# Differential attention groups: the sums leave PSUM in one copy, and the two maps are combined from SBUF

### Which function is being tuned?

```python
s = jnp.einsum('bqhtd,bkhtd->bthqk', qb, k).astype(jnp.float32)
allowed = k_chunk[None, :] <= qc[:, None]
p = jax.nn.softmax(jnp.where(allowed, s, NEG_INF), axis=-1)
a = p[:, 0] - lam * p[:, 1]
return jnp.einsum('bhqk,bkhe->bqhe', a.astype(v.dtype), v)
...
return rms_norm(o, subln_g) * (1.0 - lambda_init)
```

### What was edited?

VectorE first copies the 2 x 258 sums of a group from the PSUM pair to a new SBUF tile `osum`, float32, and releases the pair with that copy. It waits for the copy, and the reciprocal, the two scalings and the two multiply-adds read `osum` in place of PSUM. A new semaphore, `s_yb`, counts the combined groups: it guards `osum` against the next copy, and GpSimd waits on it before it squares, where it waited on the release of the pair. `osum` lies in SBUF bytes that the angle tables of the rotary step used earlier.

```diff
+        at(m_sp + 12288)
+        osum = f32(516).rearrange("p (t n) -> p t n", t=2)
...
+        s_yb = sem("diff_heads")
...
+        combined = {key: n + 1 for n, key in enumerate(group_of(m) for m in range(N_DIFF) if closes(m))}
...
-                    emptied(e, ("do", g, 3))
+                    e.wait_ge(s_yb, combined["do", g, 3])
...
-                step(e.reciprocal(rz, ov[:, :, 0:258].rearrange("p t (q e) -> p t q e", q=2)[:, :, :, 128]))
+                if combined["do", g, h] > 1:
+                    e.wait_ge(s_yb, combined["do", g, h] - 1)
+                empties(e.tensor_copy(osum, ov[:, :, 0:258]), ("do", g, h))
+                emptied(e, ("do", g, h))
+                step(e.reciprocal(rz, osum.rearrange("p t (q e) -> p t q e", q=2)[:, :, :, 128]))
                 ordered()
                 step(e.tensor_scalar(rzn, rz[:, 1, :], neglam, None, ALU.mult))
                 for q in range(2):
-                    step(e.tensor_scalar(y[:, q, h, :], ov[:, 0, q * 129:q * 129 + 128], rz[:, 0, q:q + 1], None, ALU.mult))
+                    step(e.tensor_scalar(y[:, q, h, :], osum[:, 0, q * 129:q * 129 + 128], rz[:, 0, q:q + 1], None, ALU.mult))
                 ordered()
                 for q in range(2):
-                    i = e.scalar_tensor_tensor(y[:, q, h, :], ov[:, 1, q * 129:q * 129 + 128], rzn[:, q:q + 1],
+                    i = e.scalar_tensor_tensor(y[:, q, h, :], osum[:, 1, q * 129:q * 129 + 128], rzn[:, q:q + 1],
                                                y[:, q, h, :], ALU.mult, ALU.add)
                     if q == 0:
                         step(i)
-                empties(i, ("do", g, h))
+                i.then_inc(s_yb, 1)
```

### What does the profiler show before the change?

The page is one execution under the profiler, slowest core; times in us unless marked ns, Lnnn a source line. Parts: engine busy times, 40 slices in busy tenths (PEclk is TensorE's granted clock), DMA queues, the critical chain, the costliest instruction groups (busy, mean ns, idle before and its releaser), DMA issues.

```text
span 1116.5 us, 19016 instructions; the slowest of 8 cores (1106.7 to 1116.5 us)
## 1 busy us (share of the span) xinstructions
PE 1026.7 (92%) x6704; PEld 517.7 (46%) x6704; DVE 544.8 (49%) x864; ACT 482.8 (43%) x613; POOL 270.8 (24%) x264
## 2 busy tenths in 40 slices
PE   3899999999988677899998899999999999999995
PEld 1344455555765344444444444444444444444442
DVE  3264333435455766566474573433333333334788
ACT  1223456566567688455385848200220022003334
POOL 3154301203130300036449665700000000000002
PEclk9899999999999688899999999999999999999998
DMA  9912502020565630300004202122140214020122
GB/s 130 217 30 38 114 2 38 2 39 2 98 109 96 192 114 3 114 1 1 1 1 76 38 6 72 24 53 39 38 76 1 48 29 76 1 38 1 76 114 114
DMA packets 16107, 63.06 MB, mean 56 GB/s; under 512 B 2320, under 2 KB 3600, under 8 KB 11920
## 3 DMA queue, kind: packets, MB, share of 16 engines
q0 software_dynamic: 7056, 38.28, 19.8%
q1 hardware_dynamic: 8960, 23.56, 5.9%
HBM read 89.62 MB, written 8.39 MB: 88 GB/s over the span
## 4 chain that ended last, share of the span: by engine, by line
PE 81%; DVE 7%; issue 5%; ACT 4%; DMA 2%; POOL 1%; DVEq 0%; ACTq 0%; POOLq 0%
PE psall L734 62%; PE psall L843 6%; PE psall L814 3%; PE psall L952 2%; PE psall L822 2%; DMA arena<-xt 2%; PE psall L855 2%; PE psall L759 2%; ACT arena L1065 1%; DVE psall L1271 1%; PE psall L920 1%; PE psall L740 1%; DVE arena L1296 1%; ACT arena L1040 1%; ACT arena L1070 1%
## 5 line engine op out<-in xcount | busy, mean ns | idle before, releaser
L734 PE MATMUL psall<-arena 128*128 128x512 bf16 (+1 forms) x3488 | 754.8, 375 | 3.8 <-ACT arena L1087 2.2
L734 PEld LDWEIGHTS psall<-arena 128*128 128x128 bf16 x3488 | 338.3, 98 | 387.1 <-issue 13.1
L1098 ACT ACTIVATE arena<-psall 128x1024 f32<-128x1024 f32 x64 | 65.2, 1023 | 306.0 <-PE psall L734 305.5
L1035 ACT ACTIVATE arena<-psall 128x1024 bf16<-128x1024 f32 (+1 forms) x144 | 132.7, 975 | 62.1 <-PE psall L814 61.9
L1350 DVE TENSOR_TENSOR arena<-arena,psall 128x1024 bf16<-128x1024 f32 x64 | 77.9, 1221 | 133.1 <-ACT arena L1098 132.9
L646 POOL TENSOR_TENSOR arena<-arena 128x1024 f32<-128x1024 f32 x32 | 75.4, 2357 | 91.5 <-ACT arena L1070 91.5
L843 PE MATMUL psall<-arena 128*128 128x129 bf16 x1088 | 77.6, 222 | 15.7 <-DVE arena L1190 12.3
L640 POOL DMA_DIRECT2D arena<-wp x29 | 15.9, 550 | 308.5 <-PE psall L734 298.7
L843 PEld LDWEIGHTS psall<-arena 128*128 128x128 bf16 x1088 | 64.2, 98 | 36.1 <-issue 33.9
L1040 ACT ACTIVATE arena<-psall 128x1024 bf16<-128x1024 f32 (+1 forms) x72 | 70.1, 1001 | 21.7 <-DVE psall L1271 21.7
L648 POOL TENSOR_TENSOR arena<-arena 128x1024 f32<-128x1024 f32 x32 | 75.3, 2353 | 4.6
(11 more groups left out here) (115 smaller groups left out, 793.9 us busy)
## 6 DMA issues: line engine op xcount, KB each, us to landing
arena<-wp POOLq DMA_DIRECT2D x30, 1024.0 KB, 9.6
arena<-x SPq DMA_DIRECT2D x4, 2048.0 KB, 13.2
out<-arena SPq DMA_DIRECT2D x15, 512.0 KB, 2.7
arena<-lnp SPq DMA_DIRECT2D x3, 1024.0 KB, 8.3
arena<-wp POOLq DMA_DIRECT2D x8, 256.0 KB, 20.1
arena<-xt POOLq DMA_DIRECT2D x8, 256.0 KB, 24.4
arena<-xt POOLq DMA_DIRECT2D x2, 1024.0 KB, 47.6
arena<-arena SPq DMA_DIRECT2D x32, 64.0 KB, 11.1
```

What stands on the lines that cost most here:

```text
L734: i = e.matmul(out, lhs, rhs, start=n == 0, stop=n == len(pairs) - 1)
L1035: empties(e.activation(p[:, :, 0:w], pspair(b)[:, :, 0:w], AF.Exp, scale=0.125), it)
L1098: e.activation(rl[n % 2].rearrange("p (t n) -> p t n", t=2), pspair(b), AF.Relu).then_inc(s_relu, 1)
```

### How long did it take before?

| what | value |
|---|---|
| median of 3 runs | 1117.26 us (1115.56 to 1152.38) |
| the profiled execution's own time | 1118.02 us |
| its span, slowest of 8 cores | 1116.5 us (cores 1106.7 to 1116.5) |
| PE busy | 1026.7 us, 92% |
| DVE, ACT, POOL busy | 544.8, 482.8, 270.8 us (49%, 43%, 24%) |
| the chain that ended last, by engine | PE 81%, DVE 7%, issue 5%, ACT 4%, DMA 2%, POOL 1% |
| granted TensorE clock, mean of the core | 0.967 |

### Faster or slower?

Change in run time: -0.39%.

| | before | after |
|---|---|---|
| median, 8 executions of each | 1116.33 us | 1112.01 us |
| ratio, 95% interval | | 0.9961 (0.9949 to 0.9974) |
| the profiled execution's own time | 1118.02 us | 1112.17 us |
| its span, slowest core | 1116.5 us | 1110.6 us |
| DVE busy | 544.8 us | 559.3 us |

The kernel is 4.3 us faster. Undisturbed executions alone enter the ratio. The stages are cut at starts of TensorE instructions: differential attention goes from the first product with its values to the first of chunked attention, and chunked attention to the start of its last product. L1190, the last multiply-add before, is now the new copy.

A forecast was written before the change was run, and what follows sets the result against it. TensorE was taken to bound the stretch from 128 to 372 us (busy 224.6 of 244). Shorter pair waits, about 9 us, were taken as 6, from 1117 us to 1111, likeliest 1106 to 1118, no change by the 2% bound (0.97).

The forecast's parts named there:

- The pair is free about 1.05 us sooner.: PSUM pair of the group sums: released after one copy, about 0.69 us, instead of 1.76 us after the reciprocal starts.
- Eleven waits give about 9 us, of which I take 6.: TensorE's waits for the PSUM pair, 13.5 us together: cut at 1.05 us each, about 9 us, 6 us taken.
- the allowance of 3 us: Part of the 9 us from shorter pair waits expected to turn into other waits, leaving 6 us.
- next in line: The scores' exponential on ScalarE, already 3.0 us of waits, expected to take up some of the shortened pair waits.
- Later casts hold up the fills after most groups, 1124 us.: Strongest opposing case: fills' casts queued behind combinations up to 0.8 us later, TensorE losing 0.4 us in 32 groups, 13 us.

### Why was the prediction right in its outcome, and in which steps it was wrong?

**The main cause.** Differential attention has one pair of PSUM banks for the sums of a group, and TensorE waited for VectorE to free it. The copy frees it after 0.68 us and not after 1.76. The waits for the pair fell from 13.5 to 1.5 us (slowest cores), and the time from 1116.33 to 1112.01 us. With the copy kept and the pair released only at the end of the combination, the kernel took 1140.39 us. It is the release that brings the gain, not the reads from SBUF. For the whole kernel the early release of two of the 32 groups does as much as that of all, within the intervals (1112.65 us). It takes 3.0 us from the stage, and 2.1 of them are TensorE's clock, which no longer falls there.

**What the gain consists of.** All these are from one profiled execution of each kernel. As means over the eight cores, the stage went from 241.2 to 236.1 us.

- Waits: in cores whose clock did not fall at the stage's start or behind the two waits named next, the stage went from 238.4 - 238.6 to 235.5 - 235.8 us, 2.9 us.
- TensorE's clock: before, in five of eight cores, the granted clock fell from 2.4 to 1.2 GHz behind the 1.74 and the 2.45 us wait for the pair, and these cores took 3.3 us more (241.8 against 238.5; three of them another 1.6 for a fall at the stage's start, which the change does not touch). Spread over eight cores, 5/8 x 3.3 is 2.1 us. After, no core has these two.
- Together 5.0 of the 5.1 us. Chunked attention took 1.3 us more in the mean (91.2 to 92.5), and the mean span went from 1111.5 to 1107.9 us.

With early release for the two groups behind those two waits alone, and 30 of 32 as before, the kernel took 1112.65 us and the mean span was 1107.7 us. With these two alone as before, it took 1114.58. The Trainium skill, "TensorE: Matmul & The Clock Gate", section "HAM oscillation — how this bites in real kernels", tells of waits for transfers between groups of matmuls after which the engine runs at half its clock, so that the next matmuls pay as well. The trace agrees for waits for a PSUM bank, which are shorter here than those of the page: with those two groups as before, the same wait of 2.31 us is followed by eight matmuls in 1.89 us in one core and in 3.32 us in another.

**"The pair is free about 1.05 us sooner."** Right: 0.68 us for the copy, where the 0.69 us cast was the estimate, and 1.08 us sooner. But for the longest wait the hold had been longer than that. There the small scaling of the reciprocals (128x2) took 0.94 us and not 0.23, beside a square on GpSimd (slowest core before):

```profile
192.01 2.03 POOL L699 TENSOR_TENSOR arena<-arena 128x512 f32<-128x512 f32 x2 [0.70 <-DVE arena L1190]
...
193.12 0.94 DVE L1185 TENSOR_SCALAR arena<-arena 128x2 f32<-128x2 f32 x1
```

The copy moved it out of the hold, and that wait went from 2.45 to 0.76 us, not by 1.05.

**"Eleven waits give about 9 us, of which I take 6."** The prediction cut each wait for the pair in the trace before at 1.05 us, added them up and allowed 3 us for what turns into other waits. Cut at 1.05 us each, the eleven waits of the slowest core (0.92, 1.74, 0.55, 2.45, 0.70, 1.84, 1.46, 0.83, 0.86, 0.93 and 1.21 us) add up to 10.0 us; 9.0 is the sum without the one at chunked attention. The waits for the pair gave 12.0 us in the slowest cores, and much more of it was given back than the allowance of 3 us: 2.9 us were left. The prediction had named the exponentials on ScalarE as next in line. They took 0.9 us more between the slowest cores (3.0 + 1.1 to 5.0). In core 1, whose clock stayed up at the two places in both executions, it is only 0.2 (4.1 to 4.3), while waits for banks that VectorE empties, those of the fills (projections between the attention steps) and transposes, rose from nothing to 7.0 us. The pair's waits fell there from 12.0 to 1.5 us, and 0.7 us came at value products with no releaser in the trace; this leaves 2.6 us, close to the 2.9 measured. The longest of the new waits, in the trace after:

```profile
308.17 1.04 PE L739 MATMUL psall<-arena 128*128 128x256 bf16 x8
...
311.47 0.69 DVE L1293 TENSOR_REDUCE arena<-arena 128x4 f32<-128x512 f32 x1 [0.69 <-POOL arena L704]
...
312.46 0.69 DVE L1293 TENSOR_REDUCE arena<-arena 128x4 f32<-128x512 f32 x1 [0.31 <-POOL arena L704]
313.07 1.28 DVE L1264 CAST arena<-psall 128x512 bf16<-128x512 f32 x2
...
313.89 1.86 PE L739 MATMUL psall<-arena 128*128 128x256 bf16 x8 [3.18 <-DVE arena L1264]
```

and the same place in the slowest core before:

```profile
317.82 0.95 PE L843 MATMUL psall<-arena 128*128 128x129 bf16 x14 [1.84 <-DVE arena L1190]
...
321.77 1.30 PE L734 MATMUL psall<-arena 128*128 128x256 bf16 x8 [0.62 <-DVE arena L1255]
```

VectorE could empty the fills' banks only behind the sums of squares, and these waited for GpSimd's squares, which wait for the combination. At this place the kernel before waited 1.84 us for the pair and 0.62 for the fill, 2.46 together; the early release turned it into 3.18 us for the fill, behind a combination that now takes 3.25 us and not 2.44. So the step that failed is this one: the allowance for what turns into other waits was too small, and its main part lay in another queue than the one named. The chain of combination, squares, sums and reciprocal root goes through three engines' queues, and at the end of each pair of query groups it is next in line right behind the pair. With the root, the scaling and the transposes behind it placed two steps later, the stage took 2 us less in cores whose clock stayed up; the part at VectorE's fills was not tried alone.

The wait at the first product of chunked attention shows the same. Before (core 3) and after (core 1):

```profile
371.46 0.41 PE L855 MATMUL psall<-arena 128*128 128x65 bf16 x8 [1.21 <-DVE arena L1190]
372.12 0.28 PE L822 MATMUL psall<-arena 64*128 64x256 bf16 x2 [0.25 <-ACT arena L1040]
```

```profile
361.44 0.41 PE L860 MATMUL psall<-arena 128*128 128x65 bf16 x8 [0.53 <-issue]
363.02 0.39 PE L827 MATMUL psall<-arena 64*128 64x256 bf16 x2 [1.17 <-ACT arena L1045]
```

The wait for the pair is gone, but the product stands idle 0.53 us all the same, and the scores behind it wait 1.17 us for an exponential where they waited 0.25. What one stage gains here, 0.7 us, the next one loses, 0.9 us. The rest of the 1.3 us in chunked attention, where the clock is low in all cores (0.76 of full speed in one core before) and differs from core to core, stays open.

**The clock** was missing from the prediction. It brought 2.1 us in the mean of the cores. The time of 1112 us fell beside the forecast 1111 because the waits gave 3 us less than the 6 taken, the clock gave 2 us that were not in the sum, and the kernel before measured 1116.3 us where the forecast started from 1117. Chunked attention, which was not in the sum either, took 1.3 us back. The direction and the range rest on the right mechanism; that the number came so close is luck, misses that offset each other.

**"Later casts hold up the fills after most groups, 1124 us."** The mechanism is real and the price was not: the waits at fills grew by 5.1 us in the slowest cores (0.6 to 5.7), in four places and not after most of 32 groups.

### What carries over to other kernels?

When one engine waits for a buffer that another holds through a chain of small instructions, one copy that frees it is worth the copy's cost, if the copy is shorter than the chain and its engine has room. A sum over the waits overstates it: look at each wait for what ends next behind it, through the queues of all engines, since here 12 us of waits left 3. Look also at each core's matmuls behind a wait: behind two waits out of eleven TensorE's clock fell and the stage grew longer by it, and shortening these two alone brought the kernel as much as shortening all, within the intervals (1112.65 and 1112.01 us).

### What did the hardware show that was not expected?

Behind waits of 1.7 and 2.5 us, in stretches where TensorE was otherwise busy, the granted clock fell from 2.4 to 1.2 GHz. One such fall cost 1.6 to 1.7 us, and it comes in some cores and not in others of the same execution. It does not hang on the wait alone: with 30 groups released early a wait of 1.73 us stood at the old place, and no core's clock fell. Nor does every fall cost this much: one near 313 us, in six of the eight cores before, did not sort them by the time of the stage.

VectorE's small scaling from SBUF took longer whenever it ran beside GpSimd's squares. In the trace after (timeline, slowest core):

```profile
306.42 2.04 POOL L704 TENSOR_TENSOR arena<-arena 128x512 f32<-128x512 f32 x2 [0.21 <-POOL arena L689]
...
307.42 1.06 DVE L1194 TENSOR_SCALAR arena<-arena 128x2 f32<-128x2 f32 x1
```

Here it ends at 308.48, with GpSimd's squares (308.46). Of the 64 scalings of this kind in the slowest cores before and after, seven run beside the squares and take 0.68 to 1.06 us; the other 57 take 0.23. The Trainium skill, "GPSIMD Engine Reference", section "1. Specifications", lists GpSimd's SBUF interfaces as shared with VectorE, with contention for VectorE's instructions in a two-port mode or with two inputs in SBUF. These rows fit that, though they do not tell the mode of the scaling.

A hold 0.65 us longer than the old one cost 23.7 us, and one 1.08 us shorter gained 4.3: the schedule before stood close to an edge, and the waits in the profile showed only what lay beyond it.
